# Weaving the mixers' TensorE parts into the products of the next projection

## The chip, the cores and the metric

The kernel runs on one core of a Trainium2 chip. The metric is the device time of one execution in microseconds. Three runs of the kernel before took 865.3 to 866.44 us, the median is 865.94 us.

## The reference: what is computed

One layer of a hybrid decoder over 256 prompt tokens and 8 sequences of 4 sample tokens (288 tokens in all, width 1024, float32). A normalized and modulated input is projected by one matrix; two mixers read the projections side by side, a gated linear attention (GLA, 4 heads, decay per channel) and a gated DeltaNet (GDN, 8 heads, delta rule); their gated sum goes through an output projection; a mixture of experts (one group of four, two experts in it) follows.

```python
proj = h @ w_in
qa, ka, va, ga, ra, qkv_b, zb, beta_raw, a_raw, gate_a, gate_b = _split(proj, IN_SPLITS)
...
o, S_gla = _gla_chunked(q, k, v, log_a, S_gla.astype(f32))
o_a = _rms_norm(o, gla_norm_w).reshape(B, T, GLA_VW) * jax.nn.silu(ga.astype(f32))
qkv, conv_buf = _causal_conv(qkv_b, conv_buf, w_conv)
...
o, S_gdn = _gdn_chunked(q, k, v, log_g, beta, S_gdn.astype(f32))
o_b = _rms_norm(o, gdn_norm_w).reshape(B, T, GDN_VW) * jax.nn.silu(zb.astype(f32))
merged = jax.nn.sigmoid(gate_a.astype(f32)) * o_a + jax.nn.sigmoid(gate_b.astype(f32)) * o_b
return merged.astype(h.dtype) @ w_out, S_gla, S_gdn, conv_buf
```

Inside a chunk the GDN solves a unit lower triangular system for each head; both mixers carry a state per sequence, which is read, updated and returned.

## The kernel before

The tokens are three tiles: m = 0 and 1 are 128 prompt tokens each, m = 2 the 32 sample tokens. The input projection is 72 steps of 128 output channels; step s (L656 to L680) is eight products, one for each k of the contraction, into one of four banks that are handed round (the ring), and behind them a sum of squares or a transpose for step s - 5. Its results go through ScalarE (copy out, then the logarithm form of the sigmoid) and VectorE (the convolution's taps and the gates) with lags of one to six steps.

One list, `schedule`, sets the order for every engine. Each engine's program has a function for the items that it takes part in and runs them in the list's order, so the order of an engine is fixed, and it stands still at a wait. Tables at the top say after which step a part of a mixer stands: GLA's decays, sums, scores, out and turn for the two prompt tiles (steps 10 to 27) and the samples (20 to 36), the samples' GLA states two sequences at a time (30 to 33), GDN's scores (38, 40), the solve's levels 4 to 6, values, out and turn for tile 0 (47 to 52) and tile 1 (53 to 58), the samples' GDN (59 to 65), and the updates of the samples' GDN states (66 to 69). Steps 72 to 74 have no products. In between stand items that are not of the mixers: the modulation (`ada`, `turn_mod`), the router's bias behind step 24, the convolution's rows behind step 46.

On TensorE a part is a function of a few groups of products. Each group waits for its operands, takes a bank of 4 to 7 (`take` waits until the bank's last reader is done) and signals at its last product. In `gla_states` (L715 to L746) and `gdn_update` (L951 to L965) the products of two sequences alternate, x = 0 and 1, on 4 rows each (stationary 4*128); `gdn_read` and the states' read write quarters of a bank (128*32); `gdn_level` at level 6 works on 64*64 blocks; the samples' parts have 32 rows or columns; the rest is 128*128.

Weights come in chunks of 1 MB through five slots. SyncE loads a chunk when the slot's user is done; a slot with updated states is first stored. The chunks of the states stand in the same sequence as those of the projection.

Lines of TensorE's program that the rows name: L666 products of a step, L674 its sum of squares, L494 all transposes, L707 GLA scores, L729 and L738 GLA states (update and read), L764 GLA out, L776 its state, L851 level's second products, L909 to L929 GDN out, L962 GDN update.

Of the kernel before, what the change touches and what calls it, by code (L numbers as in the profile page):

```python
# [24 lines left out]
KD = D // P  # L25
# [139 lines left out]
def _program(nc, ctx, I, O, known):  # L165
# [222 lines left out]
    def used(name):  # L388
        return f"used {chunk_of[name]}"
# [168 lines left out]
    def run(fns):  # L558
# [8 lines left out]
    def _(pe):  # L567
        PE[0] = pe

# [85 lines left out]
        def step(s):  # L655
            if s < NPROJ:  # L656
# [5 lines left out]
                for k in range(KD):  # L662
# [3 lines left out]
                    last = mm(b[:, 0:TOK], w[:, k, 128 * j:128 * j + 128], hT[:, k, :], k == 0, k == KD - 1)  # L666
                last.then_inc(mark("projected", f"proj{s} ready", *([used(name)] if j == 1 else [])), 1)
            s5 = s - 5
            if 0 <= s5 < NPROJ:
# [5 lines left out]
                if kind == "va" or (kind == "cv" and i >= 16):  # L675
# [5 lines left out]
                    last.then_inc(mark("transposed", f"tr{s5} ready"), 1)  # L681

        def gla_decays(m):
# [5 lines left out]
                .then_inc(mark("gla_products", t + "logits"), 1)  # L689

        def gla_sums(m):
# [6 lines left out]
            last.then_inc(mark("gla_products", t + "cum"), 1)  # L698

        def gla_scores(m):  # L700
# [7 lines left out]
            last.then_inc(mark("gla_products", t + "A"), 1)  # L708
            pe.wait_ge(*when(t + "ke"))
# [3 lines left out]
            last.then_inc(mark("gla_products", t + "ke transposed"), 1)  # L713

        def gla_states(c):  # L715
# [5 lines left out]
            def update(g):  # L721
                two = [take(5 + 2 * g, f"gla state {2 * c} {g}"),
                       ring_bank(f"gla states {c}") if g else take(6, f"gla state {2 * c + 1} {g}")]
                for hh in range(2):
                    h = 2 * g + hh
                    for x in range(2):
# [4 lines left out]
                        if hh:  # L731
                            last.then_inc(mark("gla_products", f"gla state product {s_} {g}"), 1)

            def read():
# [5 lines left out]
                last.then_inc(mark("gla_products", f"gla states read {c}", *([t + "oS ready"] if c == 3 else [])), 1)  # L740

            pe.wait_ge(*when("gla keys placed"))
            pe.wait_ge(*when("gla values placed"))
            read()
            update(0)
            update(1)  # L746

        def gla_out(m):
# [10 lines left out]
            for g in range(2):  # L759
# [9 lines left out]
                last.then_inc(mark("gla_products", t + f"o{g} ready"), 1)  # L769
            if m < 2:  # L770
                pe.wait_ge(*when(t + "keT"))
                for g in range(2):
# [4 lines left out]
                    last.then_inc(mark("gla_products", t + f"S{g} ready"), 1)  # L777

        def gla_turn(m):
            o, n = TILES[m]  # L780
            t = f"gla{m} "
            for g in range(2):
# [5 lines left out]
                last.then_inc(mark("gla_products", t + f"oT{g} ready"), 1)  # L788

# [9 lines left out]
        def gdn_scores(m):  # L799
# [5 lines left out]
            for g in range(2):  # L805
                b = take(4 + g, t + f"D{g}")
                mm(b[0:n, 0:HG * n], ones[0:n, 0:n], tg[0:n, HG * g:HG * g + HG, 0:n]) \
                    .then_inc(mark("gdn_products", t + f"bc{g}"), 1)
            for g in range(2):
# [4 lines left out]
                last.then_inc(mark("gdn_products", t + f"KK{g}"), 1)  # L814
            for g in range(2):
# [4 lines left out]
                last.then_inc(mark("gdn_products", t + f"QK{g}"), 1)  # L820


        def gdn_level(m, lv):
# [4 lines left out]
            for g in range(2):  # L828
# [11 lines left out]
                last.then_inc(mark("gdn_products", t + f"Y{lv} {g} ready"), 1)  # L840
            if lv == 0:
                return
# [1844 lines left out]
```

## Time and profile before

| | |
|---|---|
| median of 3 runs | 865.94 us |
| profiled execution | 859.64 us, of which span 857.8 us |
| TensorE products busy | 772.9 us, 90% |
| VectorE / ScalarE / GpSimd busy | 388.5 / 243.9 / 60.8 us |
| mean granted clock of TensorE | 0.956 of full |

Times in the rows are microseconds from the start of the span. A matmul in float32 is two instructions. Matmuls are pipelined and a group's printed duration goes beyond the start of the next, so the time of a group is read from its start to the next start. PEld is the weight load of TensorE, which can run beside its products.

### The profile page before, as it was taken

The numbers are of one execution on the slowest core, as the hardware profiler recorded it, in microseconds if no ns is written. First come the engines' busy times: TensorE is split into PE (matmuls) and PEld (weight loads), VectorE is DVE, ScalarE is ACT, GpSimd is POOL, SyncE is SP. The second block draws the span as 40 slices with busy tenths as digits, with TensorE's granted clock in tenths as the row PEclk, the third lists the DMA queues.
The fourth block names the chain that finished last, engine by engine and source line by source line (L and its number), as shares of the span: only waits on it lengthen the run. The fifth ranks groups of instructions, "written<-read, shape, count | busy, mean of one in ns | idle before, by whom it ended". The sixth has DMA issues, their size and how long they took to land.

```text
span 857.8 us, 11954 instructions
## 1 busy us (share of the span) xinstructions
PE 772.9 (90%) x4502; PEld 516.9 (60%) x4502; DVE 388.5 (45%) x1096; ACT 243.9 (28%) x605; POOL 60.8 (7%) x139
## 2 busy tenths in 40 slices
PE   4799998999899998999999999983999999999982
PEld 2466666778666776888877777873344344434432
DVE  2300022775777988356472695224234242423232
ACT  2211112576546443333342233210110111011102
POOL 5000000000400101100000300000000000000001
PEclk9999999999899999999999999975899999999996
DMA  9968887313267644131235668998699999999941
GB/s 263 393 210 292 297 291 245 100 53 98 84 197 246 197 111 110 29 99 50 84 90 169 189 185 257 343 397 323 258 387 397 396 390 399 392 393 399 390 163 57
DMA packets 119649, 202.01 MB, mean 235 GB/s; under 512 B 7908, under 2 KB 65655, under 8 KB 119543
## 3 DMA queue, kind: packets, MB, share of 16 engines
q1 hardware_dynamic: 111156, 191.28, 64.1%
q0 software_dynamic: 3248, 7.78, 2.9%
q10 hardware_dynamic: 5190, 2.19, 0.9%
q8 instruction: 38, 0.62, 0.3%
q14 instruction: 17, 0.14, 0.0%
HBM read 188.25 MB, written 12.53 MB: 234 GB/s over the span
## 4 chain that ended last, share of the span: by engine, by line
PE 64%; DVE 13%; DMA 9%; SPq 6%; ACT 3%; issue 3%; ACTq 1%; DVEq 0%; POOL 0%; POOLq 0%
PE bank L666 24%; PE bank L1104 14%; SPq L2593 6%; PE bank L1012 4%; PE bank L494 4%; DMA arena<-in_w_exp_down 4%; PE bank L607 2%; PE bank L1149 2%; DVE arena L1374 2%; DMA arena<-in_x_sample 1%; PE bank L851 1%; DMA out_gdn_s<-arena 1%; PE bank L729 1%; DMA arena<-h_rows,arena 1%; PE bank L857 1%
## 5 line engine op out<-in xcount | busy, mean ns | idle before, releaser
L666 PE MATMUL bank<-arena 128*128 128x288 f32 x1152 | 301.5, 417 | 5.8 <-ACT arena L2180 1.5
L666 PEld LDWEIGHTS bank<-arena 128*128 128x128 f32 x1152 | 218.4, 194 | 74.1 <-issue 14.3
L1104 PE MATMUL bank<-arena 128*64 128x512 f32 x768 | 174.1, 606 | 9.2 <-DVE arena L1941 7.7
L1104 PEld LDWEIGHTS bank<-arena 128*64 128x64 f32 x768 | 56.6, 138 | 108.2 <-issue 106.1
L494 PE MATMUL bank<-arena 128*128 128x128 f32 (+5 forms) x388 | 63.3, 296 | 34.4 <-DMA arena<-h_rows,arena 9.3
L494 PEld LDWEIGHTS bank<-arena 128*128 128x128 f32 (+5 forms) x388 | 45.4, 145 | 63.1 <-issue 30.4
L2147 ACT ACTIVATE arena<-arena 128x288 f32<-128x288 f32 (+1 forms) x56 | 25.0, 448 | 115.7 <-DVE arena L1359 110.3
L1949 DVE SCALAR_TENSOR_TENSOR arena<-bank,arena 128x256 f32<-128x256 f32 x64 | 30.7, 479 | 27.5 <-PE bank L1149 27.5
L1374 DVE SCALAR_TENSOR_TENSOR arena<-arena 128x312 f32<-128x312 f32 x72 | 39.2, 544 | 2.5
L1926 DVE SCALAR_TENSOR_TENSOR arena<-bank,arena 128x512 f32<-128x512 f32 x8 | 5.5, 692 | 70.2 <-ACT arena L2345 70.2
L2042 ACT ACTIVATE arena<-arena 128x288 f32<-128x288 f32 (+4 forms) x60 | 33.0, 550 | 2.0
L1012 PE MATMUL bank<-arena 128*128 128x288 f32 x128 | 32.6, 409 | 1.0 <-ACT arena L2147 1.0
L1149 PE MATMUL bank<-arena 128*128 128x288 f32 x128 | 33.2, 413 | 0.0
L1149 PEld LDWEIGHTS bank<-arena 128*128 128x128 f32 x128 | 23.7, 190 | 12.3 <-issue 6.5
L2180 ACT ACTIVATE arena<-bank 128x288 f32<-128x288 f32 x40 | 16.1, 403 | 50.6 <-PE bank L666 28.2
L2341 ACT ACTIVATE arena<-bank 128x512 f32<-128x512 f32 x8 | 4.8, 597 | 87.6 <-PE bank L1104 87.6
L607 PE MATMUL bank<-arena 128*32 128x256 f32 x384 | 26.2, 398 | 3.6 <-DMA arena<-in_w_ada 3.6
L1359 DVE SCALAR_TENSOR_TENSOR arena<-arena 128x288 f32<-128x288 f32 (+1 forms) x56 | 25.8, 461 | 6.4 <-ACT arena L2042 6.3
L1012 PEld LDWEIGHTS bank<-arena 128*128 128x128 f32 x128 | 23.8, 190 | 7.4 <-ACT arena L2147 1.2
L2040 ACT ACTIVATE arena<-arena 128x288 f32<-128x288 f32 (+4 forms) x60 | 27.5, 458 | 1.9
L2430 POOL COPY arena<-arena 128x3 f32<-128x3 f32 x24 | 7.4, 309 | 263.7 <-ACT arena L2175 263.7
L2351 ACT ACTIVATE arena<-bank 128x512 f32<-128x512 f32 x8 | 4.8, 598 | 72.7 <-PE bank L1104 72.7
(359 smaller groups left out, 870.9 us busy)
## 6 DMA issues: line engine op xcount, KB each, us to landing
arena<-in_w_in SPq DMA_DIRECT2D x36, 1024.0 KB, 6.5
arena<-in_w_exp_gate SPq DMA_DIRECT2D x8, 4096.0 KB, 24.8
arena<-in_w_exp_up SPq DMA_DIRECT2D x8, 4096.0 KB, 27.6
arena<-in_w_exp_down SPq DMA_DIRECT2D x8, 4096.0 KB, 28.4
arena<-in_w_ada SPq DMA_DIRECT2D x24, 1024.0 KB, 9.9
arena<-in_state_gla SPq DMA_DIRECT2D x4, 1024.0 KB, 5.8
out_gla_s<-arena SPq DMA_DIRECT2D x4, 1024.0 KB, 9.0
out_gdn_s<-arena SPq DMA_DIRECT2D x4, 1024.0 KB, 8.6
```

The lines of the kernel that those rows point to most:

```text
L494: return T.transpose(out, in_, ident[0:n, 0:n])
L607: last = mm(b[32 * q:32 * q + 32, 0:256], csT[:, NC9 * k:NC9 * k + 32], w[:, kk, 256 * q:256 * q + 256], k == 0, k == KD - 1)
L666: last = mm(b[:, 0:TOK], w[:, k, 128 * j:128 * j + 128], hT[:, k, :], k == 0, k == KD - 1)
L1012: last = mm(pm[d % 3][:, 0:TOK], w[:, k, 128 * j:128 * j + 128], GA[:, k, :], k == 0, k == KD - 1)
L1104: last = mm(out[SLOTS * x:SLOTS * x + SLOTS, :], lhs[:, k, SLOTS * x:SLOTS * x + SLOTS], wt[:, k, 512 * half:512 * half + 512], k == 0, k ...
L1149: last = mm(pm[SCATTER_BANK[d]][:, 0:TOK], yt[0:PAIR, 128 * d:128 * d + 128], DT_[0:PAIR, :])
L1359: V.scalar_tensor_tensor(sg, y, 0.0, sg, ALU.min, ALU.subtract) \
L1374: V.scalar_tensor_tensor(y, x[:, j:j + YW], wv(j), y, ALU.mult, ALU.add) \
L1949: V.scalar_tensor_tensor(xT[:, d, 0:SEQ], src[:, 0:SEQ], modT[:, 40 + d, 0:1], xT[:, d, 0:SEQ], ALU.mult, ALU.add)
L2040: A.activation(dst, dst, ACT.Exp, scale=-1.0).then_inc(mark(kind, event + " exp"), 1)
L2042: A.activation(dst, dst, ACT.Ln, bias=one[0:n]).then_inc(mark(kind, event), 1)
L2593: sp.dma_start(into[:, 0:n, :].rearrange("p a (k n) -> p (a k) n", k=4 if kind == 2 else KD), wts[kind][experts].rearrange("a (k p) n -> p ...
```

## The change

TensorE's functions of the mixers become generators that yield behind each group of products that signals. `run` no longer issues such a part where it stands: it keeps it, and each step issues one piece of it behind each of its products k = 0 to 6. What is left comes behind the step's own transposes, and ahead of any item of another kind. A part that stood between step s and step s + 1 so comes inside step s + 1. The other engines' programs are unchanged.

```diff
+    WOVEN = ('gla_decays', 'gla_sums', 'gla_scores', 'gla_states', 'gla_out', 'gla_turn', 'gdn_scores', 'gdn_level', 'gdn_values', 'gdn_read', 'gdn_out', 'gdn_update', 'gdn_turn')
+    def run(fns, weave=None):
         for item in schedule:
             f = fns.get(item[0])
             if f is not None:
-                f(*item[1:])
+                if weave and item[0] not in WOVEN and item[0] != "step":
+                    weave(True)
+                part = f(*item[1:])
+                if item[0] in WOVEN and weave:
+                    weave(False, part)
...
+        parts = []
+        def advance():
+            if parts and next(parts[0], "done") == "done":
+                parts.pop(0)
+        def weave(all_of_it, part=None):
+            if part is not None:
+                parts.append(part)
+            while all_of_it and parts:
+                advance()
...
                     last = mm(b[:, 0:TOK], w[:, k, 128 * j:128 * j + 128], hT[:, k, :], k == 0, k == KD - 1)
+                    if k < KD - 1:
+                        advance()
                 last.then_inc(mark("projected", f"proj{s} ready", *([used(name)] if j == 1 else [])), 1)
...
                         last = tr(b[0:n, 128 * m:128 * m + 128], src[:, o:o + n], 128)
                     last.then_inc(mark("transposed", f"tr{s5} ready"), 1)
+            weave(True)
...
                         if hh:
                             last.then_inc(mark("gla_products", f"gla state product {s_} {g}"), 1)
+                            yield
...
-            read()
-            update(0)
-            update(1)
+            yield from read()
+            yield from update(0)
+            yield from update(1)
...
                                             start=s_ == 0 and g == 0, stop=s_ == NSEQ - 1, skip_group_check=True)
+                    yield
             last.then_inc(mark("gdn_products", used(("rgdn", c)), *([t + "Ss"] if c == 3 else [])), 1)
+            yield
...
                         if j == HG - 1:
                             last.then_inc(mark("gdn_products", f"gdn state product {s_} {g}"), 1)
+                            yield
```

Every other part gets a `yield` behind each of its `then_inc` in the same way. In the two update loops shown the yield stands inside the loop over x, behind each sequence's signal.

## Rows read from the trace of the kernel before

**Rows 1.** The page: TensorE's busy time (us, share, instructions), and the chain by engine.

```profile
PE 772.9 (90%) x4502; PEld 516.9 (60%) x4502; DVE 388.5 (45%) x1096; ACT 243.9 (28%) x605; POOL 60.8 (7%) x139
...
PE 64%; DVE 13%; DMA 9%; SPq 6%; ACT 3%; issue 3%; ACTq 1%; DVEq 0%; POOL 0%; POOLq 0%
```

**Rows 2.** Windows: stretch, length, each engine's busy us (instructions), granted clock, DMA, GB/s.

```profile
222.00:260.00 38.00, 34.83 (x207) 24.04 (x206) 27.52 (x70) 15.69 (x46) 4.94 (x18) 0.91 0.48 146
...
98.00:498.00 400.00, 377.70 (x2407) 292.87 (x2407) 243.79 (x648) 167.14 (x439) 37.37 (x95) 0.99 0.45 139
```

**Rows 3.** Waits of TensorE, 98 to 513 us: total, times, longest.

```profile
PE bank L738 <- issue: 3.2, 1, 3.2
...
PE bank L851 <- ACT arena L2268: 2.4, 1, 2.4
PE bank L707 <- DVE arena L1223: 2.3, 1, 2.3
```

**Rows 4.** Timeline of TensorE, full-array work: start, duration, line, operation, shape, instructions.

```profile
171.90 1.89 PE L764 MATMUL bank<-arena 128*128 128x256 f32 x8
173.63 1.90 PE L776 MATMUL bank<-arena 128*128 128x256 f32 x8
...
350.24 4.05 PE L666 MATMUL bank<-arena 128*128 128x288 f32 x16
354.12 1.95 PE L839 MATMUL bank<-arena 128*128 128x128 f32 x16
```

**Rows 5.** Timeline of TensorE around the second GLA states part.

```profile
238.04 0.65 PE L674 MATMUL bank<-arena 128*128 128x288 f32 x2
238.62 1.07 PE L738 MATMUL bank<-arena 128*32 128x256 f32 x16
239.62 2.00 PE L729 MATMUL bank<-arena 4*128 4x256 f32 x16
241.55 4.15 PE L666 MATMUL bank<-arena 128*128 128x288 f32 x16
245.54 0.65 PE L674 MATMUL bank<-arena 128*128 128x288 f32 x2
```

**Rows 6.** Timeline of the weight loads, the same part; idle before in brackets.

```profile
238.62 0.59 PEld L738 LDWEIGHTS bank<-arena 128*32 128x32 f32 x16 [0.39 <-issue]
...
241.55 3.69 PEld L666 LDWEIGHTS bank<-arena 128*128 128x128 f32 x16 [0.33 <-issue]
```

**Rows 7.** Timeline of TensorE, two GDN updates with projection 67 between them.

```profile
491.56 2.05 PE L962 MATMUL bank<-arena 4*128 4x128 f32 x32
...
497.62 2.05 PE L962 MATMUL bank<-arena 4*128 4x128 f32 x32
```

**Rows 8.** Timeline of TensorE, the projection behind the first GLA states part.

```profile
231.43 6.78 PE L666 MATMUL bank<-arena 128*128 128x288 f32 x16
```

**Rows 9.** Timeline of TensorE, projection 70; idle before and its releaser in brackets.

```profile
513.21 2.28 PE L666 MATMUL bank<-arena 128*128 128x288 f32 x4 [1.42 <-DMA arena<-in_w_in]
```

**Rows 10.** Chain that ended last, in order of time: start, us, what.

```profile
284.76 2.08 DVE arena L1542 x8
...
498.64 8.62 DMA out_gdn_s<-arena
```

**Rows 11.** Timeline, GDN out and turn of tile 1, TensorE and VectorE.

```profile
425.16 1.95 PE L909 MATMUL bank<-arena 128*128 128x128 f32 x16
...
430.52 4.05 PE L666 MATMUL bank<-arena 128*128 128x288 f32 x16
433.73 1.23 DVE L1712 TENSOR_TENSOR arena<-arena 128x1024 f32<-128x1024 f32 x1 [0.61 <-ACT arena L2051]
435.01 1.09 PE L494 MATMUL bank<-arena 128*128 128x128 f32 x8 [0.44 <-DVE arena L1712]
```

**Rows 12.** Timeline behind level 4 of tile 0: last subtraction, last activation.

```profile
351.11 0.68 DVE L1639 TENSOR_TENSOR arena<-arena,bank 128x512 f32<-128x512 f32 x1
...
354.32 0.41 ACT L2180 ACTIVATE arena<-bank 128x288 f32<-128x288 f32 x1
```

More of the change, by code:

```diff
@@ L732, in update @@
                             last.then_inc(mark("gla_products", f"gla state product {s_} {g}"), 1)
+                            yield
             def read():
@@ L769, in gla_out @@
                 last.then_inc(mark("gla_products", t + f"o{g} ready"), 1)
+                yield
             if m < 2:
@@ L777, in gla_out @@
                     last.then_inc(mark("gla_products", t + f"S{g} ready"), 1)
+                    yield
         def gla_turn(m):
@@ L788, in gla_turn @@
                 last.then_inc(mark("gla_products", t + f"oT{g} ready"), 1)
+                yield
         def conv_out():
@@ L808, in gdn_scores @@
                     .then_inc(mark("gdn_products", t + f"bc{g}"), 1)
+                yield
             for g in range(2):
@@ L814, in gdn_scores @@
                 last.then_inc(mark("gdn_products", t + f"KK{g}"), 1)
+                yield
             for g in range(2):
@@ L820, in gdn_scores @@
                 last.then_inc(mark("gdn_products", t + f"QK{g}"), 1)
+                yield
         def gdn_level(m, lv):
@@ L840, in gdn_level @@
                 last.then_inc(mark("gdn_products", t + f"Y{lv} {g} ready"), 1)
+                yield
             if lv == 0:
@@ L852, in gdn_level @@
                 last.then_inc(mark("gdn_products", t + f"ZT{lv} {g}"), 1)
+                yield
                 if lv < levels - 1:
@@ L858, in gdn_level @@
                     last.then_inc(mark("gdn_products", t + f"Z{lv} {g}"), 1)
+                    yield
         def gdn_values(m):
@@ L870, in gdn_values @@
                 last.then_inc(mark("gdn_products", t + f"kT{g}"), 1)
+                yield
             if m == 1:
@@ L877, in gdn_values @@
                     last.then_inc(mark("gdn_products", t + f"kS{g}"), 1)
+                    yield
             if m == 2:
@@ L885, in gdn_values @@
                     last.then_inc(mark("gdn_products", t + f"kS{g}"), 1)
+                    yield
             for g in range(2):
@@ L898, in gdn_values @@
                 last.then_inc(mark("gdn_products", t + f"y{g}"), 1)
+                yield
         def gdn_out(m):
@@ L910, in gdn_out @@
                     last.then_inc(mark("gdn_products", t + f"qS{g}"), 1)
+                    yield
                 if m == 2:
@@ L916, in gdn_out @@
                     last.then_inc(mark("gdn_products", t + f"qS{g}"), 1)
+                    yield
             for g in range(2):
@@ L923, in gdn_out @@
                 last.then_inc(mark("gdn_products", t + f"o{g} ready"), 1)
+                yield
             if m < 2:
@@ L930, in gdn_out @@
                     last.then_inc(mark("gdn_products", t + f"S{g} ready"), 1)
+                    yield
         def gdn_read(c):
@@ L948, in gdn_read @@
                                             start=s_ == 0 and g == 0, stop=s_ == NSEQ - 1, skip_group_check=True)
+                    yield
             last.then_inc(mark("gdn_products", used(("rgdn", c)), *([t + "Ss"] if c == 3 else [])), 1)
+            yield
         def gdn_update(c):
@@ L965, in gdn_update @@
                             last.then_inc(mark("gdn_products", f"gdn state product {s_} {g}"), 1)
+                            yield
         def gdn_turn(m):
@@ L977, in gdn_turn @@
                 last.then_inc(mark("gdn_products", t + f"oT{g} ready"), 1)
+                yield
         def router_bias():
@@ L1184, in final @@
                             last.then_inc(mark("transposed", f"y{g}{m} ready"), 1)
-        run(locals())
+        run(locals(), weave)
     @block.vector
```

2 lines of the change are left out of this document (1 added, 1 removed).

## The prediction

> **What bounds the kernel now.** The page comes first. TensorE is busy for 90% of the span, no other engine for half of it, and the chain that ended last lies on TensorE for 64% [rows 1]. That is a mean over stages, so next comes the table of windows for the stretch the diff touches, the mixers with their 72 projections: of 400.0 us TensorE works 377.7, which leaves 22.3 us of idle time that any reordering can win [rows 2]. The list of waits says where they lie [rows 3]: a few single waits of 1 to 3 us at the first or an inner instruction of a part, where the part needs something from VectorE, ScalarE or a transfer. Some in that list stand at items that are not woven (the router bias, the convolution's rows, a projection that waits for its bank), and the change can't touch them. The timeline of TensorE then gives the prices. One projection is 16 instructions of 288 columns and takes 3.88 us from start to start (350.24 to 354.12), so 0.485 us for one k; a part of 8 full-array instructions of 256 columns takes 1.73 us (171.90 to 173.63), 0.213 us for each; both run at their column rate with nothing between them [rows 4].
>
> After the mixers the chain runs from a stored state through the load of the last projections' weights, those two projections, the output projection, the router and the gather into the experts [rows 10]. The loads of the first expert slots that come free wait for that chain, so I let whatever TensorE gains or loses before 513 us pass to the end one to one.
>
> **What the change does to the order.** A part that stood between projection s and s+1 is now cut at its yields, and one piece is issued behind each of the products k = 0 to 6 of projection s+1; what is left follows its transposes. No instruction, transfer or wait goes away. No DMA issue moves. VectorE's, ScalarE's, GpSimd's and SyncE's programs are as they were, and their waits for pieces (state updates, the stores and loads of slots behind them) come when the pieces come.
>
> **Full-array pieces cost nothing by themselves.** Both neighbours run at column rate, in whatever order [rows 4].
>
> **Pieces with a smaller stationary shape do cost.** Rows 5 show one such part among full-array work. From the start of the two L674 instructions to the part it is 0.58 us instead of 0.485, and the projection behind the part takes 3.99 us (241.55 to 245.54) instead of 3.88: about 0.21 us for entering and leaving. The weight loads tell why: at each change of shape the load engine has idled 0.33 to 0.39 us and begins only when the first product of the new shape begins [rows 6], so that load is not hidden. Besides, four tiles abreast end raggedly: 16 instructions of 256 columns four abreast would be 0.85 us and take 1.00 (L738). The whole surcharge of one lone part of this kind reads from rows 7: 497.62 - 491.56 = 6.06 us for part and projection, less 3.88, less 1.71 (32 instructions of 128 columns, two abreast) = 0.47 us. So one more insertion costs 0.21 to 0.47 us; I take 0.21 to 0.22 where the last instruction stands alone and 0.35 where four stand abreast.
>
> By the Trainium skill (TensorE: Matmul & The Clock Gate, its specification table) TensorE may pull weight loads ahead of products in flight, and if that held across shapes an insertion would be free; the same skill (TensorEngine Tiling (Array Packing), Key Properties) says that a change of tiling mode drains the engine. The weight loads of this trace side with the second, since at either change of shape they come late [rows 6]; the first is the ground of rival C below.
>
> The sum, term by term:
>
> 1. GLA states, four parts. Before, one costs 245.54 - 238.04 - 0.485 - 3.88 = 3.13 us [rows 5]. After, it is five insertions: the read 0.85 + 0.35, and twice a first piece and a second piece. The cut falls inside a pair: the two sequences' products run two abreast (16 instructions of 256 columns in 1.93 us where eight full ones take 1.73), and the yield after each sequence's last product puts a projection's product between the two. So the first piece is 0.85 + 0.22, the second, alone, 0.43 + 0.22. Together 1.20 + 2 x 1.72 = 4.64, which is 1.5 us more, four times: **+6.1** (bounds 4 and 9).
> 2. GDN updates, four parts, cut in the same way. Before 6.06 - 3.88 = 2.18 us [rows 7]; after 2 x (0.85 + 0.22 + 0.21 + 0.22) = 3.0. The first is on the path: +0.8. The second and third stay in the shadow of the load for which the last pair of projections waits. The fourth ran in that shadow before (TensorE still idled 1.42 us behind it for the load [rows 9]) and now runs inside projection 70, behind the wait: 3.0. **+3.8** (bounds 2.5 and 5).
> 3. The other small-shaped pieces: the sample parts of both mixers and the prompt's level 6. Counted from the yields they go from some 15 groups to some 49, 34 more round trips, of which about 11 changes of shape were paid inside a group already: 34 x 0.21 - 11 x 0.1 = **+6.0** (bounds 3.5 and 10).
> 4. Waits covered. A wait at a part's first piece is now preceded by one product, so 0.49 us of it is hidden, no more, since TensorE takes its queue in order; waits inside a part are hidden by one product for each piece between. Scores 0.5, states 0.5 (3.2 becomes 2.7), level 4 of tile 0 some 2.2: its wait for ScalarE's copy (L2268, 2.4 us) shrinks to 1.5 by the product between, its first wait by 0.5, and the clock that it lost comes back in part; level 4 of tile 1 0.8; the three value parts 0.6, 1.3 and 0.9; the samples' scores and reads 0.6. **-7.4** (bounds -4 and -11; the larger gain adds the clock lost behind the states' wait, where the granted clock averages 0.91 of full [rows 2] and a projection takes 6.78 us instead of 4.08 [rows 8], 2.7 us, which I otherwise keep).
> 5. Waits made. Out and turn stand one projection apart. Before, the out part ended, a whole projection (3.9 us) covered the chain of state, squares, rstd and normalizing on VectorE and ScalarE, and the turn waited 0.44 us [rows 11]. Woven, the last product of out comes 8.34 us after its start instead of 5.36 (six pieces of about 0.9 us and six products of 0.485), and only two products of that projection and one of the next are left behind it. The chain from that product to the normalized rows took 434.96 - 430.52 = 4.4 us, 0.3 of it for the first half of the state, which is then done already; hence ready at 12.4 us, and TensorE is there at 9.73: a wait of 2.7 where 0.44 stood, net +2.1. The same working gives +1.35 for tile 0 (four pieces) and +2.0 for the samples. Queued behind that wait on TensorE are seven products of the next projection. **+5.4** (bounds 2 and 8).
> 6. The solve's levels 5 and 6 stand one projection apart too. The last piece of a level comes with two products left; VectorE's two subtractions follow, then its gating step and five activations on ScalarE stand in front of the copy of Y that the third piece of the next level needs: from the start of the last subtraction to the end of those activations 354.73 - 351.11 = 3.6 us [rows 12]. With 0.2 us before the first subtraction, 0.6 for it and 0.6 for the copy that is 5.0 us after the last piece; TensorE meanwhile has five products and two pieces of half the columns of rows 4, 5 x 0.485 + 2 x 0.87 = 4.2. So that piece waits some 0.7 us, four times: **+2.8** (bounds 0 and 5).
> 7. Where VectorE sets the pace (about 147 to 188 and 277 to 333 us in the chain, of which [rows 10] show one line), its inputs from the scores, sums and out parts come one product later each: 0.8, 0.8 and 0.9, **+2.5** (bounds 0 and 5).
>
> Also weighed, and taken at nothing: the bank that the GLA states take from the ring now lies one name behind the running projection's and so waits for ScalarE's eviction of the projection before; by the same durations that eviction ends 0.7 us before the piece asks, and if it is late by more, that adds. The placing of keys by GpSimd's queue starts 1.1 us later at most and was itself waiting for other issues.
>
> Sum 6.1 + 3.8 + 6.0 - 7.4 + 5.4 + 2.8 + 2.5 = +19.2 us. The profiled execution took 859.64 us (span 857.8 and 1.8 around it), so 878.9; the median of the runs shown stands 6.3 us above that execution, and on its scale it is **885 us**.
>
> **The rivals.**
> A. A heavier one: the new waits of terms 5 and 6 (up to 2.7 us) let the granted clock fall, as behind the states' wait, where a projection took 6.78 us instead of 4.08 [rows 8]. Three more such falls are +8; and with 0.47 us for each of some 62 more insertions, +16, half of it on the path, it is 19 + 16 = +35: 901 us. For it: two of the new waits are near the length of the one that cost the clock. Against it: the 2.3 us in front of L707 [rows 3] did not.
> B. A lighter one: insertions cost little beyond the lost pairs, and waits overlap with the surcharges, so that terms 3 and 6 vanish and term 1 keeps its 3.4 us of lost pairs: 3.4 + 3.0 - 7.4 + 5.4 + 2.5 = +7: 873 us. For it: terms 5 and 6 shrink by whatever time TensorE itself loses in the projection between.
> C. It ends faster. Mechanism: weight loads of the small shapes are fetched under the full-array product in front, so insertions and terms 1 to 3 are nil but for the fourth update's 2.0 us, and the wait of the states stays short enough that the clock holds. Then 2.0 - 7.4 - 2.7 + 5.4 = -3: 863 us, and 857 if the turns are reached late enough not to wait. It decides if an insertion costs under about 0.05 us. Against it: rows 6, and the pairs that the yields part.
> D. The weave does not take place, because parts are flushed at once as the item behind them is no woven one. In the schedule only the first GLA turn has that fate (the router bias follows it). 866 us.
>
> **How the numbers follow.** My forecast 0.58, A 0.15, B 0.12, C 0.10, D with small cancellations 0.05. So slower by over 0.2% (about what a measurement of this kernel can tell from no change) 0.85, within it 0.05, faster 0.10. The range goes from below B, 870, to A, 900; C and D lie outside.
>
> **What would show it.** In the profile after, TensorE's busy time should be up by 10 to 16 us at unchanged instruction counts, and its idle time in the mixers not down by more than a few us: L738 and L851 shorter, L494 behind VectorE's L1712 longer (0.4 to about 2.7 us). A projection with a state part woven in should take 8 to 9 us, and projection 70 about 7 us. Busy time unchanged would prove the insertion price wrong, turns without a wait would prove term 5 wrong, and a wait for the last weights that grows would mean that the mixers' gain or loss does not reach the end.

## The result, and the profile after

The woven kernel takes 899.19 us (median of 4 runs, 898.13 to 902.66), the kernel before 865.62 us in the same comparison: ratio 1.040, 95% interval 1.035 to 1.044. It is slower, as forecast, but by 33.6 us where 19.2 were worked out.

The page of the kernel after, TensorE's busy time and the chain by engine (as rows 1):

```profile
PE 809.6 (90%) x4502; PEld 520.1 (58%) x4502; DVE 391.3 (44%) x1096; ACT 242.5 (27%) x605; POOL 60.6 (7%) x139
...
PE 68%; DVE 11%; DMA 7%; SPq 6%; ACT 4%; issue 3%; ACTq 1%; DVEq 0%; POOL 0%; POOLq 0%
```

As many instructions as before, and 36.7 us more busy time; VectorE and ScalarE are nearly unchanged. The profiled execution took 898.13 us, 38.5 more than that of before [rows 1].

The table of windows, first for the stretch from 98 us to the start of projection 70 (it starts at 552 us instead of 513), then for the GLA states and the GDN updates alone; columns as in rows 2:

```profile
98.00:552.00 454.00, 426.82 (x2505) 307.43 (x2498) 257.39 (x686) 170.11 (x449) 37.60 (x95) 0.95 0.43 131
...
236.00:284.00 48.00, 48.00 (x205) 26.03 (x201) 26.81 (x65) 12.05 (x36) 1.32 (x8) 0.82 0.56 172
526.00:564.00 38.00, 38.00 (x212) 25.99 (x211) 26.68 (x88) 12.88 (x33) 0.00 (x0) 0.91 0.66 192
```

Projection 70 starts 39 us later and the span ends 38.5 us later: what TensorE loses in the mixers reaches the end nearly one to one, as assumed. (The output projection even starts 40.9 us later, at 563.69 instead of 522.76 us; 2.4 us of that are made good behind it.) Of the stretch, 27.2 us are idle (23.5 before). The rest is busy time, and the last two lines show a thing that the forecast did not have: without one microsecond of idle time the granted clock is 0.82 and 0.91.

The loss has three parts. I sum (1 - granted clock) x length over windows of 8 us and call it clock loss; busy time less clock loss is then about what the work takes at full clock. For the mixers, up to projection 70, in us:

| | length | idle | busy at full clock | clock loss |
|---|---|---|---|---|
| before | 415 | 23.5 | 386.5 | 5.0 |
| after | 454 | 27.2 | 406.5 | 20.3 |
| difference | +39 | +3.7 | +20.0 | +15.3 |
| forecast | +19.2 | +3.3 (terms 4 to 7) | +15.9 (terms 1 to 3) | 0 |

The +15.3 is too much for the medians: the profiled execution of before is 6.3 us quicker than that kernel's median at a granted clock of 0.956, where executions near the median have 0.947 to 0.951 and span times clock is nearly the same in all (817 to 824 us), so that of the 33.6 us between the medians about 10 are the clock (an estimate, 33.6 - 20.0 - 3.7).

The work row understates the insertions: the fourth GDN update stood inside this stretch before (at 509.74 us) and stands behind its end after (at 552.72 us, inside projection 70). The forecast's terms 1 to 3 without it, and with all the work of the second and third update, come to +12.3 (6.1 + 6.0 + 3 x 0.8 - 2.2) where +20.0 was measured.

The waits of TensorE in that stretch (columns as in rows 3):

```profile
PE bank L494 <- DVE arena L1762: 6.4, 3, 2.7
PE bank L766 <- issue: 2.8, 1, 2.8
PE bank L887 <- ACT arena L2318: 2.8, 3, 1.6
PE bank L1044 <- DVE arena L1827: 2.7, 1, 2.7
PE bank L686 <- ACT arena L2225: 2.5, 2, 2.3
PE bank L686 <- ACT arena L2230: 2.2, 1, 2.2
...
PE bank L885 <- ACT arena L2314: 1.4, 2, 0.7
```

L1762 is L1712 of before, L766 is L738, L887 is L851. The turns' longest wait is 2.7 us (forecast 2.7), the states' 2.8 (2.7), the longest at L887 1.6 (1.5). The rest of L887 is level 5's, 0.6 twice, and level 6 waits 0.7 twice at L885 (0.7 for each of the four). These waits came out as worked out. L1044 is the router's bias and L686 a projection that waits for its bank, both of which the prediction took to be out of the change's reach: the bias waits 2.7 us where it waited 1.8, the projections 4.7 in all where they waited 2.8.

The timeline of TensorE in the second GLA states part (as rows 5), first the part of it at full clock and then the end:

```profile
249.83 0.75 PE L686 MATMUL bank<-arena 128*128 128x288 f32 x2
250.51 1.13 PE L756 MATMUL bank<-arena 4*128 4x256 f32 x6
251.57 0.75 PE L686 MATMUL bank<-arena 128*128 128x288 f32 x2
252.25 0.69 PE L756 MATMUL bank<-arena 4*128 4x256 f32 x2
252.87 0.75 PE L686 MATMUL bank<-arena 128*128 128x288 f32 x2
253.56 1.13 PE L756 MATMUL bank<-arena 4*128 4x256 f32 x6
254.61 1.33 PE L686 MATMUL bank<-arena 128*128 128x288 f32 x2
255.87 1.22 PE L756 MATMUL bank<-arena 4*128 4x256 f32 x2
257.02 3.25 PE L686 MATMUL bank<-arena 128*128 128x288 f32 x6
```

One k of the projection in front of a small piece takes 0.68 us from start to start (249.83 to 250.51) where it takes 0.485 alone, and a second piece of 2 instructions 0.62 (252.25 to 252.87) where 0.43 was counted for its columns: an insertion costs about 0.2 + 0.2 = 0.4 us, not 0.21. And at 254.61 everything takes nearly double: one k 1.26 us, the piece 1.15. That is the lower level of the clock, 1.2 instead of 2.4 GHz, and TensorE has not waited since 235.87 us.

Two GDN updates on the timeline, and full-array pieces beside that:

```profile
545.06 1.15 PE L1010 MATMUL bank<-arena 4*128 4x128 f32 x14
546.14 0.75 PE L686 MATMUL bank<-arena 128*128 128x288 f32 x2
...
552.72 1.15 PE L1010 MATMUL bank<-arena 4*128 4x128 f32 x14
...
308.52 1.05 PE L846 MATMUL bank<-arena 128*128 128x128 f32 x8
309.41 0.65 PE L686 MATMUL bank<-arena 128*128 128x288 f32 x2
309.89 1.05 PE L846 MATMUL bank<-arena 128*128 128x128 f32 x8
```

From update to update it takes 7.66 us where 6.06 stood [rows 7]. One k between two full-array pieces takes 0.48 us: nothing is added.

### The profile page after: what moved, and what is told of

Same layout as the page of the kernel before. It is cut to its first block, busy times and chain, and to the rows that moved or that the text cites. A ratio compares the mean times of both kernels' runs of the same rounds, so it can differ in the third digit from the quotient of the medians.

```text
span 896.3 us, 11954 instructions
## 1 busy us (share of the span) xinstructions
PE 809.6 (90%) x4502; PEld 520.1 (58%) x4502; DVE 391.3 (44%) x1096; ACT 242.5 (27%) x605; POOL 60.6 (7%) x139
## 4 chain that ended last, share of the span: by engine, by line
PE 68%; DVE 11%; DMA 7%; SPq 6%; ACT 4%; issue 3%; ACTq 1%; DVEq 0%; POOL 0%; POOLq 0%
PE bank L686 27%; PE bank L1154 13%; SPq L2643 6%; PE bank L494 4%; PE bank L1062 4%; DMA arena<-in_w_exp_down 3%; PE bank L627 2%; PE bank L1199 2%; PE bank L756 2%; PE bank L1010 1%; DMA arena<-in_x_sample 1%; PE bank L887 1%; DMA arena<-h_rows,arena 1%; PE bank L992 1%; DVE arena L1424 1%
## 5 line engine op out<-in xcount | busy, mean ns | idle before, releaser
L686 PE MATMUL bank<-arena 128*128 128x288 f32 x1152 | 342.7, 434 | 6.2 <-ACT arena L2225 2.5
L686 PEld LDWEIGHTS bank<-arena 128*128 128x128 f32 x1152 | 214.6, 199 | 80.6 <-issue 31.7
L1062 PE MATMUL bank<-arena 128*128 128x288 f32 x128 | 32.6, 408 | 1.0 <-ACT arena L2197 1.0
L1199 PE MATMUL bank<-arena 128*128 128x288 f32 x128 | 33.2, 413 | 0.0
L1199 PEld LDWEIGHTS bank<-arena 128*128 128x128 f32 x128 | 23.7, 190 | 12.4 <-issue 6.5
L627 PE MATMUL bank<-arena 128*32 128x256 f32 x384 | 27.2, 409 | 2.9 <-DMA arena<-in_w_ada 2.9
L2391 ACT ACTIVATE arena<-bank 128x512 f32<-128x512 f32 x8 | 4.8, 597 | 87.4 <-PE bank L1154 87.4
L1062 PEld LDWEIGHTS bank<-arena 128*128 128x128 f32 x128 | 23.8, 189 | 7.4 <-ACT arena L2197 1.2
L2230 ACT ACTIVATE arena<-bank 128x288 f32<-128x288 f32 x40 | 15.9, 397 | 38.2 <-PE bank L494 22.3
L2097 ACT ACTIVATE arena<-bank,arena 128x288 f32<-128x288 f32 x17 | 8.5, 498 | 64.6 <-PE bank L696 56.4
```

Of the source, the lines that this page charges most:

```text
L627: last = mm(b[32 * q:32 * q + 32, 0:256], csT[:, NC9 * k:NC9 * k + 32], w[:, kk, 256 * q:256 * q + 256], k == 0, k == KD - 1)
L1062: last = mm(pm[d % 3][:, 0:TOK], w[:, k, 128 * j:128 * j + 128], GA[:, k, :], k == 0, k == KD - 1)
L1199: last = mm(pm[SCATTER_BANK[d]][:, 0:TOK], yt[0:PAIR, 128 * d:128 * d + 128], DT_[0:PAIR, :])
```

## The experiments

Each kernel is the woven one with the edit shown. The kernel before ran on the same chip each time, with medians of 864.1 to 867.4 us.

**Two sequences kept together.** In both update loops the yield comes once for the pair.

```diff
                             last.then_inc(mark("gla_products", f"gla state product {s_} {g}"), 1)
-                            yield
+                            if x:
+                                yield
```

> The changed kernel, but in the two state updates the yield stands behind both sequences' products, so a pair is no longer parted and 16 insertions of a small shape fall away. Against the changed kernel's 899 us. Price theory (an insertion costs 0.40 us, as the changed kernel's rows read, and the parted pairs 8 x 0.43 + 8 x 0.21 us): 16 x 0.40 + 5.1 = 11.5 less, 888 us, with the stretches of low clock where they were. Clock theory (small pieces between products pull TensorE to its lower clock even where it does not wait): the stretches of low clock behind the states and the updates, which hold no wait, shrink too and some 5 to 7 us more go: 881 to 883 us.

882.25 us, ratio 1.020 (1.014 to 1.027). Idle 30.3 us, work at full clock 398.0, clock loss 9.7. Half as many update pieces take away 8.5 us of work and 10.6 us of clock loss, 3.1 us of idle time come back; the price of the insertions alone would have ended at 888. The products still have 4 rows each, but the two sequences' now always run side by side. The clock falls less: it is 1.00 over the first three updates (511 to 531 us), and over the states, again without idle time, 0.91 instead of 0.82:

```profile
235.00:271.00 36.00, 36.00 (x196) 21.78 (x188) 25.77 (x65) 12.02 (x37) 1.32 (x8) 0.91 0.65 202
```

**Only the full-array parts, only the small-shaped ones.** A predicate `woven(part, m, lv)` in `run` decides which parts are kept for weaving; the others run in one where they stand.

```diff
-                    weave(False, part)
+                    weave(not woven(*item), part)
```

With only the full-array parts (no GLA states, GDN reads, updates, decays, nothing of the samples, no level 6):

> Only the parts whose stationary shape is the full array are woven (the prompt tiles' sums, scores, out, turn, values, levels 4 and 5); sample parts, states, updates, level 6 and decays stand as before the change. Against 865.6 us before. Waits alone: -6 covered, +3.4 at the two turns, +1.2 at level 5, +2.5 where VectorE paces, so 866 to 868 us, and the clock as before. If waits of 2 us and more are enough to lower the clock, the falls behind the ring wait, the router bias and the turn appear as in the changed kernel: 872 to 875 us. If the small shapes make nothing of the loss (rival), it is near the changed kernel, 895 us.

875.39 us, ratio 1.012 (1.005 to 1.018), about the time expected if waits of 2 us and more lower the clock (872 to 875).

> The complement: only the small-shaped parts are woven (states, reads, updates, sample parts, level 6, decays). If the loss adds up from the two halves, this one takes what the full-shaped half does not: 899 - (867 - 866) = 898 us by the price and clock theory, with the low clock behind the states and the updates. If the turns and levels of the prompt carry the loss, 870 us.

897.11 us, ratio 1.037 (1.030 to 1.044). The work at full clock says it plainly: 386.0 us with the full-array parts woven (386.5 before), 408.0 with the small ones. All of the insertions' price is in the small shapes. The full-array parts still lose time, by idle time (31.6 us, 8.1 more than before) and by a clock loss of 15.4 us. Here level 6 runs in one, right behind a woven level 5, and waits up to 2.6 us for it, and the turns wait as forecast:

```profile
PE bank L888 <- ACT arena L2317: 5.1, 2, 2.6
PE bank L494 <- DVE arena L1765: 4.9, 3, 2.7
```

The two halves lose 9.4 and 31.1 us, together 40.5, more than the whole (33.6). They are not additive: level 6 waits in the first half alone, and the clock loss of either (15.4 and 22.0) is not its share of the whole (20.3).

**Only where a wait is covered.** GLA's scores of tile 0, level 4 and the values of both tiles are woven.

> Only the parts are woven that hold a wait inside which full-array products can cover: GLA scores of tile 0, level 4 and values of both prompt tiles. Expected from the changed kernel's rows: -0.5, -2.7, -0.8, -0.6, -1.3, so 865.6 - 6 = 860 us. If whatever is gained there is given back at the next fixed wait, 865 us.

865.41 us, ratio 1.001 (0.998 to 1.003): nothing gained. The waits of this kernel for ScalarE's copy, of level 4 and now of level 5 of either tile too, and the one of level 5 of tile 0:

```profile
PE bank L890 <- ACT arena L2321: 5.8, 3, 2.1
...
360.15 1.85 PE L890 MATMUL bank<-arena 128*128 128x128 f32 x8 [2.06 <-ACT arena L2321]
```

What level 4 gains behind the product that it is woven into, level 5 loses: it follows right behind and its copy is not ready (2.06 us).

**Full shapes in the state updates.** The products of both updates take full operands, in as many instructions, columns and pieces.

```diff
-                        last = mm(two[x][:, 256 * hh:256 * hh + 256], keaP[rows, s_ // 4, 128 * h:128 * h + 128],
-                                  vaP[rows, s_ // 4, 256 * h:256 * h + 256])
+                        last = mm(two[x][:, 256 * hh:256 * hh + 256], ident, hT[:, h, 0:256])
```

The GDN update is changed in the same way, with 128 columns, here and in the following edits of rows.

> The woven kernel with the products of both state updates made on full 128x128 operands, as many instructions on as many columns and in the same pieces at the same places. It leaves out the state updates' own products, so the new states are not computed. Theory 1, the clock falls in the states' and updates' stretches because the small-shaped pieces (4 and 1 partitions) stand in them: with full shapes the clock holds there, and the insertions of these pieces cost nothing. Against the 899 us of the woven kernel that is at least 4 us for the insertions and about 7 to 10 us for the clock: 882 to 888 us, clock loss between 98 us and the end of the mixers about 10 us in place of 20. Theory 2, the clock falls whatever the shape of what is woven in, because of the waits made: only the price of the insertions goes, about 895 us, clock loss still near 20 us.

(Its "1 partitions" is a slip: the products of the GDN update have 4 rows as well, 4*128 in the timelines above.)

885.67 us, ratio 1.024 (1.021 to 1.026). Work at full clock 403.5 us, 3.0 less, and clock loss 11.8, 8.5 less. In the stretches of the states and the updates:

```profile
237.00:277.00 40.00, 40.00 (x209) 28.94 (x209) 26.81 (x65) 12.98 (x37) 1.05 (x7) 0.96 0.60 185
519.00:553.00 34.00, 33.85 (x209) 29.34 (x208) 24.99 (x84) 10.44 (x27) 0.00 (x0) 1.00 0.64 190
```

0.96 and 1.00 in place of 0.82 and 0.91. What is left at the states, 1.7 us, stands directly behind the wait of 3.4 us in front of the first part. So within these stretches, but for that, the clock falls with the shape of what is woven in, not with the weaving: theory 1.

**The turns back in one.** `gdn_out` and `gdn_turn` are not woven.

> The woven kernel with the output products and the turns of the heads (gdn_out, gdn_turn) not woven but run in one piece each where they stand. The fifth term of the forecast said that the turns' waits for VectorE cost 5.4 us. Theory 1, they do, and the insertions of these pieces (some 1.8 us) and the fall of the clock behind the 2.7 us wait (about 1.6 us) go with them: 890 us, waits of a turn for VectorE's product at most 0.9 us again. Theory 2, the waits are made good elsewhere (the next step waits instead) and only the insertions go: 896 to 898 us.

891.71 us, ratio 1.032 (1.029 to 1.036). The waits of the turns:

```profile
PE bank L494 <- DVE arena L1765: 1.3, 2, 0.9
```

They are 5.1 us less than in the woven kernel (6.4), where term 5 of the forecast said 5.4. Idle time in the mixers is 5.1 us less too (22.1), work at full clock 1.1 us less, and the time 7.5 us less (6.4 by the two ratios, which are taken on different chips). In the profiled execution the clock loss is as large as in the woven kernel (20.5 us): it does not go with the turns' waits.

**The wait covered, without a follower.** Only GLA's scores of tile 0 and the values of both tiles are woven.

> Only three parts are woven: the scores of head 0 (their wait for the decays) and the values of both tiles (their wait for level 6); every other part runs in one, level 4 too, so that level 5 does not come to stand right behind a woven level 4 as it did in the version with chosen parts. Theory 1, a wait that is covered without an early follower is a gain that stays: some 2.4 us less than the kernel before, 863 to 864 us. Theory 2, whatever is gained is given back by the next wait or by the clock: 865.5 to 866.5 us.

862.45 us, ratio 0.998 (0.9955 to 1.0005). Against the version with level 4 the idle time falls from 23.8 to 20.6 us. It points to the gain expected, but the interval does not exclude that nothing is gained.

**32 rows in place of 4.** What is it in the small shape? The same woven pieces, insertions and columns, with 32 rows at work.

```diff
-                        rows = slice(32 * (s_ % 4), 32 * (s_ % 4) + DT)
-                        last = mm(two[x][:, 256 * hh:256 * hh + 256], keaP[rows, s_ // 4, 128 * h:128 * h + 128],
-                                  vaP[rows, s_ // 4, 256 * h:256 * h + 256])
+                        rows = slice(32 * (s_ % 4), 32 * (s_ % 4) + 32)
+                        last = mm(two[x][:, 256 * hh:256 * hh + 256], ident[rows, :], hT[rows, h, 0:256])
```

> The woven kernel with the products of both state updates on 32 rows instead of 4 (stationary 32x128), as many instructions on as many columns, in the same pieces at the same places. It leaves out the state updates' own products, so the new states are not computed. The insertions stay, since the shape is still not that of the full array. Theory 1, the clock falls because of the interruptions, in which TensorE changes shape and nothing flows: as in the woven kernel, 896 to 902 us, clock loss between 98 us and the end of the mixers near 20 us. Theory 2, it falls because so few rows of the array are at work in the pieces: eight times as many rows bring it near the version with full shapes, 886 to 892 us, clock loss near 12 us.

889.44 us, ratio 1.029 (1.023 to 1.035). The timeline from the first states part into the second, and the windows of the two stretches:

```profile
235.24 1.07 PE L766 MATMUL bank<-arena 128*32 128x256 f32 x16 [3.01 <-issue]
...
244.95 1.07 PE L766 MATMUL bank<-arena 128*32 128x256 f32 x16
245.95 0.75 PE L686 MATMUL bank<-arena 128*128 128x288 f32 x2
246.63 1.13 PE L756 MATMUL bank<-arena 32*128 32x256 f32 x6
247.69 0.75 PE L686 MATMUL bank<-arena 128*128 128x288 f32 x2
248.37 0.69 PE L756 MATMUL bank<-arena 32*128 32x256 f32 x2
...
235.00:276.00 41.00, 40.77 (x208) 22.02 (x208) 26.82 (x65) 12.98 (x39) 1.32 (x8) 1.00 0.60 186
517.00:552.00 35.00, 34.41 (x208) 23.55 (x207) 25.47 (x84) 10.66 (x27) 0.00 (x0) 1.00 0.62 183
```

Every duration is that of the woven kernel at full clock (0.75, 1.13, 0.75, 0.69), so the price of an insertion is the same; work at full clock is 406.8 us against 406.5. But the clock stays full through both stretches, and the loss in the mixers is 6.8 us in place of 20.3. My own reading until then, that the interruptions lower the clock, fell here: there are as many of them.

**The same data on 4 rows.** That edit had also changed what is multiplied. This one goes back to 4 rows and keeps the data.

```diff
-                        rows = slice(32 * (s_ % 4), 32 * (s_ % 4) + 32)
+                        rows = slice(32 * (s_ % 4), 32 * (s_ % 4) + DT)
```

> The version with 32 rows had also changed the data (an identity matrix times activations in place of keys times values). This one has the same data as that version, on 4 rows. It leaves out the state updates' own products, so the new states are not computed. Theory 1, the number of rows at work decides: back to the woven kernel, 896 to 902 us, granted clock about 0.8 in the stretch of the GLA states. Theory 2, the data decide (most of an identity matrix is zero): as with 32 rows, about 889 us, the clock full in that stretch.

900.80 us, ratio 1.043 (1.037 to 1.048): the woven kernel's time. Granted clock of the two stretches (234 to 282 and 527 to 564 us):

```profile
234.00:282.00 48.00, 47.63 (x203) 26.19 (x204) 26.91 (x65) 13.04 (x38) 1.32 (x8) 0.82 0.60 180
527.00:564.00 37.00, 37.00 (x213) 25.38 (x212) 25.59 (x84) 10.68 (x26) 0.00 (x0) 0.95 0.61 180
```

0.82 again, so the rows decide, not the data. Between this and the last kernel nothing but the number of rows differs: 11.4 us. The stretches are read from one execution each, but the mean granted clock of whole executions says the same: 0.937 to 0.943 in the four on 4 rows, 0.950 to 0.959 in the four on 32.

4 rows alone are not enough, though. In the kernel before, the second to fourth states part run in one on 4 rows, some 2 us each, and the granted clock is 1.00 in every window of 2 us from 238 to 262 us; the window of the second:

```profile
240.00:242.00 2.00, 2.00 (x18) 1.49 (x15) 1.21 (x4) 1.94 (x7) 0.00 (x0) 1.00 0.73 222
```

So it matters how such products are placed, too: woven in with the pairs parted the clock falls, woven in pairs it falls less (the first experiment), and in short parts of their own it did not.

**Long runs of small products, nothing woven.** Each update does its products four times over in one piece, once on the kernel's own 4 rows, once on 32 rows of the other data.

```diff
-                for hh in range(2):
+                for hh in (0, 1, 0, 1, 0, 1, 0, 1):
```

> Nothing is woven, as in the kernel before, but every product of both state updates is done four times over in one piece (the added products repeat the same sums). A GLA states part has 16 such instructions in 1.93 us and a GDN updates part 32 in 1.97 us, so each of the four parts of either kind is longer by 5.8 and 5.9 us: 23 us, and 17 to 24 us (a part may hide in the wait for the weights of the last projections). Theory 1, long unbroken runs of the small shape do not lower the clock, only the alternation does: 866 + 40 to 47 = 906 to 913 us, and in these stretches the granted clock stays at full but behind waits. Theory 2, the small shape lowers the clock by itself, and the more the longer it runs: the stretches of some 7.8 us go at a granted clock well under 0.9, 920 us and more.

> The version in which nothing is woven and each product of both state updates is done four times over, now on 32 rows with an identity matrix times activations. It leaves out the state updates' own products, so the new states are not computed. Theory 1, the rows at work decide: 906 to 913 us in place of 944, with the granted clock near 1 in the stretches of 7.8 us, but for a fall behind the wait of 3 us that may stay. Theory 2, small shapes lower the clock whatever their rows: 930 us and more.

943.56 and 910.02 us, one run each. First the timeline of the 4 rows at the second and third states part, with the windows of its states and its updates, then the timeline of the 32 rows at the first three states parts.

```profile
253.66 10.83 PE L761 MATMUL bank<-arena 4*128 4x256 f32 x64
264.42 5.52 PE L689 MATMUL bank<-arena 128*128 128x288 f32 x16
...
271.36 11.44 PE L761 MATMUL bank<-arena 4*128 4x256 f32 x64
...
230.00:308.00 78.00, 77.70 (x395) 56.54 (x395) 26.17 (x65) 11.71 (x35) 1.32 (x8) 0.65 0.39 122
545.00:605.00 60.00, 60.00 (x569) 52.44 (x568) 23.00 (x80) 10.56 (x25) 0.00 (x0) 0.72 0.46 133
```

```profile
235.31 14.02 PE L761 MATMUL bank<-arena 32*128 32x256 f32 x64
...
257.01 7.18 PE L761 MATMUL bank<-arena 32*128 32x256 f32 x64
264.12 4.15 PE L689 MATMUL bank<-arena 128*128 128x288 f32 x16
...
269.68 7.17 PE L761 MATMUL bank<-arena 32*128 32x256 f32 x64
```

On 32 rows a run of 64 instructions goes at full clock (7.17 us). On 4 rows it takes 10.8 to 11.4, and the projection behind it 5.5 where 4.15 is printed at full clock; over the states of that kernel the granted clock is 0.65 and over the updates 0.72. No alternation is needed. (Rows and data both differ between these two; that the data alone do nothing was seen in the woven kernel only.) One exception on 32 rows: the first states part, behind a wait of 2.7 us, runs wholly at the lower level (14.02).

**A version that is faster.** The three woven parts, and the GLA states on 32 rows whose padding is set to zero, so that what is computed stays the same; GpSimd does it in its idle time at the start.

```diff
-                        rows = slice(32 * (s_ % 4), 32 * (s_ % 4) + DT)
+                        rows = slice(32 * (s_ % 4), 32 * (s_ % 4) + 32)
...
+            G.memset(keaP, 0.0)
+            pool.wait_ge(*when("read cb1"))
+            G.memset(vaP, 0.0)
```

> The version with three woven parts and, beside it, the products of the GLA states on 32 rows in place of 4: GpSimd sets the keys and values of these rows to zero early in the kernel, when it has nothing else to do, so the sums stay what they were. Theory 1, the fall of the clock at the states (granted 0.76 to 0.83 from 226 to 242 us in the kernel before and in the version with three parts, 3.4 us) comes from the pieces with 4 rows and not from the wait of 3 us in front of them: it goes, and the time is 3 to 3.5 us under that version, 859 us where the kernel before takes 864.5. Theory 2, the wait lowers the clock: the fall stays, 862 to 863 us.

862.87 us where the kernel before took 867.41, ratio 0.9955 (0.9926 to 0.9985): 0.4% faster than the kernel before. The expectation of its cause failed, though:

```profile
230.97 1.93 PE L769 MATMUL bank<-arena 128*32 128x256 f32 x16 [2.77 <-issue]
232.84 3.78 PE L759 MATMUL bank<-arena 32*128 32x256 f32 x16
236.55 6.30 PE L689 MATMUL bank<-arena 128*128 128x288 f32 x16
```

The fall behind the states' wait is still there in its profiled execution (the read takes 1.87 us from start to start instead of 1.00), so at that place it is the wait, as theory 2 said, or a thing not varied here. What this version has over the one with three woven parts (0.998) is less than their intervals can tell apart, and I put no cause to it. Nor does it show what padding does for the clock, since the later states parts were at full clock on 4 rows already.

## Why the forecast was right in sign and wrong in size

**The order of the work, the path to the end.** Right. Projection 70 moved by 39.0 us and the end by 38.5. The wait for the last weights [rows 9] is gone, as said.

**Full-array pieces at nothing.** Right: 0.48 us between two pieces, and 386.0 us of work at full clock with only these woven, against 386.5.

**Terms 1 to 3, the insertions.** The mechanism was right, the size was not: +20 us against +15.9, by 0.4 us for an insertion where 0.21 to 0.22 was taken. The 0.21 was what one lone part costs at its entry and exit, with eight products in a row behind it [rows 5]; the other row, 0.47 for a lone part [rows 7], was the nearer one, and the forecast kept it only as an upper bound. For term 1 the states at full clock show it: from read to read 9.71 us (235.24 to 244.95 on 32 rows) where 7.50 stood (238.04 to 245.54 [rows 5]), +2.2 for each of four, 8.8 instead of 6.1. For term 2 one update takes 1.6 us more (7.66 instead of 6.06) where 0.8 was counted. In the stretch of the table the updates make 2.6 us of it (3 x 1.6, less 2.2 for the fourth, which has left it), and that leaves some 8.6 of the 20.0 us for term 3, where 6.0 were forecast. Of these, 6.5 are in the samples' GDN: from its scores to the first update the work at full clock was 49.0 us (439.91 to 491.56 us) and is 55.5 with 32 rows (457.5 to 517.0 us).

By the Trainium skill (TensorEngine Tiling (Array Packing), Key Properties) a change of tiling mode drains the engine. The trace agrees, with some 0.2 us at the entry into a small piece and 0.2 at its exit.

Rival C, that loads would be fetched across shapes, is out with these numbers, and so is B, that insertions would cost little; D is out since the parts do stand between the products.

**Terms 4 to 7, the waits.** Right together (+3.7 us against +3.3), and the waits of terms 4 to 6 that are shown, one by one (2.8 and 1.6, 2.7, 0.6 to 0.7 us above). Term 5 alone was tested: 5.1 us of wait against 5.4. Term 7 was not tested by itself, but the waits for a bank and of the router's bias, in the stretches that it names or next to them, are 2.8 us longer together, near its 2.5; that the change can't touch these waits, as the prediction held, was wrong. Slips in its arithmetic are small: 1.73 us for 8 instructions are 0.216 for each, not 0.213; term 5's 9.73 is 9.8 and its 2.1 is 2.2; 859.64 + 19.2 is 878.8.

**The clock.** This is the step that failed. The sum put the change of the granted clock at nothing (term 4 even kept the loss behind the states' wait as it was, and only rival A had a price for more); it is +15.3 us in the profiled executions, about 10 between the medians. With 32 rows in place of 4 and all else as woven the time is 889.4 us, 4.4 above the forecast of 885, roughly what the insertions cost beyond theirs. The other 10 to 11 us are the clock, and they come and go with the rows at work in the woven pieces (889.4 and 900.8 us). The forecast's own sign showed that something was missing: TensorE's busy time is up by 36.7 us, not by 10 to 16.

Rival A named the clock and a time, 901 us, that is near the measured one, but for another reason: it put three falls behind the new waits of the turns and levels. (Its other half, insertions at 0.47 us, was the nearer price.) With the turns' waits taken away the clock loss stayed at 20.5 us, and with 32 rows all those waits stood and it was 6.8. In the woven kernel some 12 of the 20 us lie in the stretches of the states and updates, 8.6 elsewhere; in the version with three woven parts, which has none of the new waits, 6.8 lie elsewhere. That leaves some 2 us for the waits made in this execution; in others of the woven versions it is between nothing and 5 (5.1 to 12.1 us elsewhere). The row that could have warned was there: the stretch of the GLA states already had a granted clock of 0.91 before [rows 2]. I read it as the price of the wait in front. Both causes exist: on 32 rows run in one, the fall behind the wait is still there.

**Where the covered waits went.** A gain of 7.4 us from covered waits was forecast; by the lists of waits some 5 us were there, and the clock loss of 1.7 us behind level 4 went too. But the turns and levels that follow one step behind gave it back (terms 5 and 6). Where only parts without such a follower were woven, idle time is 3 us under that of before.

**What stays open.** Why a wait of about 3 us is followed by a fall in some executions (before, the last version) and not in another (3.0 us in the woven kernel on 32 rows), and why rows at work matter at all: the runs show that they do, not by what, nor how many 4-row products it takes in which order. Falls at 162 to 202 us stand in the woven kernels and at 186 to 202 us in versions with few parts woven, but not in the profiled execution of before; in the woven kernel two waits of 2.3 and 2.7 us (163.75 and 193.69 us) lie there, and no run varied them by themselves.

## What to carry to other kernels

Weaving parts into full-array products is free only for parts that use the full array; each piece of another stationary shape costs about 0.4 us here, so keep such parts in one piece, and don't cut between products that run side by side. A wait that is covered by cutting a part is only a gain if the next dependent part does not come closer by it. And read the granted clock of a stretch with its shapes, not only with its waits. Padding a small contraction to 32 rows cost no time here (a states part takes 1.93 us on either, at full clock); whether rows of zeros hold the clock up as rows of data did, no run shows.

## What the runs showed of the hardware that I had not expected

- TensorE's granted clock falls to its lower level in stretches without any idle time, when products on 4 rows are woven in or run long: 0.82 for the woven states and 0.65 where they ran long and unbroken, against 1.00 with 32 rows woven. The columns, instructions and durations at full clock are the same, so 32 rows cost no more than 4.
- The fall does not need alternation with full-array work, and needs no wait: it comes in the middle of a stretch (254.61 us in the kernel after).
